# First expert step moved into the query product, and the last value step shared by two engines

**Profile.** The page is one execution under the profiler, slowest core; times in us unless marked ns, Lnnn a source line. Parts: engine busy times, 40 slices in busy tenths (PEclk is TensorE's granted clock), DMA queues, the critical chain, the costliest instruction groups (busy, mean ns, idle before and its releaser), DMA issues.

```text
span 2897.4 us, 36994 instructions
## 1 busy us (share of the span) xinstructions
PE 2427.3 (84%) x13796; PEld 1693.6 (58%) x13796; DVE 1718.9 (59%) x3151; ACT 649.4 (22%) x908; POOL 698.6 (24%) x798
## 2 busy tenths in 40 slices
PE   5899999999999999979867777777777777777777
PEld 2499999999998999969722222223223322222223
DVE  2258669669688554545565555555575755555541
ACT  1142333333323453345310111111001101111100
POOL 3311110110110000000143433333343343333331
PEclk9999999999999999989889999999999999999998
DMA  8978776775766545535699999999999999999995
GB/s 277 342 259 274 233 272 203 228 266 181 253 232 202 166 147 166 162 118 167 238 419 422 422 422 422 422 422 421 422 422 422 388 421 421 422 422 422 422 421 207
DMA packets 209534, 910.31 MB, mean 314 GB/s; under 512 B 18629, under 2 KB 18629, under 8 KB 134149
## 3 DMA queue, kind: packets, MB, share of 16 engines
q0 software_dynamic: 111776, 713.34, 61.2%
q1 hardware_dynamic: 97611, 194.98, 21.1%
HBM read 902.09 MB, written 7.86 MB: 314 GB/s over the span
## 4 chain that ended last, share of the span: by engine, by line
PE 53%; DMA 38%; DVE 5%; issue 3%; POOL 1%; ACT 0%; POOLq 0%; DVEq 0%; SPq 0%; ACTq 0%
DMA vRing<-in_peer_v,idxV 33%; PE ps L565 13%; PE ps L569 12%; PE ps L567 12%; PE ps L798 10%; DMA modRing<-in_w_mod 3%; PE ps L590 2%; DMA uRow<-in_peer_u,idxU 2%; DVE uRow L1659 1%; PE ps L540 1%; DVE acc L1323 1%; DMA raw<-in_w_in 1%; PE ps L501 0%; PE ps L602 0%; DVE wL L1250 0%
## 5 line engine op out<-in xcount | busy, mean ns | idle before, releaser
L798 PE MATMUL ps<-vRing,diag 128*128 128x512 f32 x2304 | 1060.6, 605 | 359.7 <-DMA vRing<-in_peer_v,idxV 331.6
L798 PEld LDWEIGHTS ps<-vRing,diag 128*128 128x128 f32 x2304 | 418.5, 191 | 1000.0 <-issue 893.0
L1659 DVE SCALAR_TENSOR_TENSOR uRow<-uRow,ps 128x2048 f32<-128x2048 f32 x288 | 655.6, 2286 | 514.2 <-DMA uRow<-in_peer_u,idxU 487.6
L565 PE MATMUL ps<-actH,wH 128*128 128x288 f32 x2816 | 850.7, 302 | 26.7 <-DVE actL L1222 17.0
L567 PE MATMUL ps<-actL,wH 128*128 128x288 f32 x2816 | 836.0, 297 | 0.0
L569 PE MATMUL ps<-actH,wL 128*128 128x288 f32 x2816 | 833.1, 296 | 0.0
L1250 DVE TENSOR_TENSOR wL<-raw,wH 128x1024 fp32r<-128x1024 f32 x352 | 429.2, 1224 | 377.8 <-ACT wH L842 376.0
L565 PEld LDWEIGHTS ps<-actH,wH 128*128 128x128 f32 x2816 | 532.9, 189 | 56.2 <-issue 42.3
L569 PEld LDWEIGHTS ps<-actH,wL 128*128 128x128 f32 x2816 | 535.2, 190 | 0.0
L842 ACT ACTIVATE wH<-raw 128x1024 fp32r<-128x1024 f32 x352 | 372.4, 1060 | 723.0 <-PE ps L569 687.6
L567 PEld LDWEIGHTS ps<-actL,wH 128*128 128x128 f32 x2816 | 534.0, 190 | 0.1
(11 more groups left out here) (206 smaller groups left out, 919.5 us busy)
## 6 DMA issues: line engine op xcount, KB each, us to landing
raw<-in_w_in SPq DMA_DIRECT2D x224, 512.0 KB, 4.2
restRing<-in_w_mod POOLq DMA_DIRECT2D x128, 512.0 KB, 5.4
modRing<-in_w_mod POOLq DMA_DIRECT2D x64, 512.0 KB, 8.4
raw<-in_w_b_out SPq DMA_DIRECT2D x32, 512.0 KB, 3.6
raw<-in_w_a_out SPq DMA_DIRECT2D x32, 512.0 KB, 3.6
raw<-in_w_o SPq DMA_DIRECT2D x32, 512.0 KB, 3.6
raw<-in_w_q SPq DMA_DIRECT2D x32, 512.0 KB, 3.8
uRow<-in_peer_u,idxU POOLq DMA_INDIRECT x288, 16.5
```

The costliest lines, as they stand in the source:

```text
L565: nc.tensor.matmul(out, wh, actH[:, kc, :], start=(kc == 0), stop=False, skip_group_check=True)
L798: mm = nc.tensor.matmul(ps[:, 4 + n, :], diag[:, k, :], vRing[:, k % 4, n * 512:(n + 1) * 512], start=(first and k == 0), stop=True, skip_ ...
L1659: V.scalar_tensor_tensor(out=row, in0=row, scalar=1.0, in1=ps[:, 0:4, :].rearrange("p b n -> p (b n)"), op0=ALU.mult, op1=ALU.mult, accum_ ...
```

**Timings so far.**

- median of 3 executions: 2891.51 us (2891.43 to 2900.38)
- profiled execution: 2899.17 us, span 2897.4 us
- mean granted TensorE clock: 0.979 of full
- PE busy: 2427.3 us (84%)
- DVE busy: 1718.9 us (59%)
- chain that ended last: PE 53%, DMA 38%, DVE 5%, issue 3%
- largest DMA queue: 713.34 MB gathered, software queue

**Computes.**

```python
def block(ub):
    q = (ub @ w_q).reshape(PEER_BLOCK, N_PEER_HEADS, 2, D_SUBKEY)
    s = jnp.einsum('thpk,hpnk->thpn', q, sub_keys).astype(jnp.float32)
    v, i = lax.top_k(s, TOPK)
    cand = (v[:, :, 0, :, None] + v[:, :, 1, None, :]).reshape(PEER_BLOCK, N_PEER_HEADS, TOPK * TOPK)
    sc, pos = lax.top_k(cand, TOPK)
    i1 = jnp.take_along_axis(i[:, :, 0], pos // TOPK, axis=-1)
    i2 = jnp.take_along_axis(i[:, :, 1], pos % TOPK, axis=-1)
    eid = (i1 * N_KEYS + i2).reshape(PEER_BLOCK, N_PEER_HEADS * TOPK)
    g = jax.nn.softmax(sc, axis=-1).reshape(PEER_BLOCK, N_PEER_HEADS * TOPK).astype(ub.dtype)
    act = jax.nn.gelu(jnp.einsum('td,tkd->tk', ub, peer_u[eid]), approximate=False)
    return jnp.einsum('tk,tkd->td', g * act, peer_v[eid])
...
u2 = x * (1 + sc2) + sh2
f = _peer(u2.reshape(N * L, D_MODEL), w_q, sub_keys, peer_u, peer_v).reshape(N, L, D_MODEL)
x = _layernorm(ALPHA * x + (1 + g2) * f, ln2_g, ln2_b)
```

**Patch.** Step 0's u rows are gathered into three slots while the query product runs; nine of its 16 dots run inside the product, the other seven right behind it. The fourth slot holds u2 of the first prompt tile meanwhile, which TensorE turns in the product's first group. The scores of the first two heads are formed in the product, and so are the choices for steps 0 and 1. The prompt tiles' u2 is kept in SBUF (`u2First`, `u2Last`), while PSUM banks 0 to 3 take the turns of residuals and gates, now placed among the value rows of step 0; the samples' u2 stays in PSUM. The two LN rows are loaded after those turns. In the last value step TensorE takes the eight odd rows; VectorE adds the eight even rows in a slot of the u ring, and applies gate and residual to that sum; the rows come through a ring of seven, four slots of v and three of u.

```diff
-        g2pRep = at("g2pRep", 106496, [P, NCH, P])
+        g2pRep = at("g2pRep", 3 * R + 8192, [P, NCH, P])
         diag = at("diag", 106496, [P, TOPK, P])
         g2sRep = at("g2sRep", 114688, [P, NCH, TS])
         g2P = at("g2P", 116736, [P, D])
-        lnG = at("lnG", 143360, [P, D])
-        lnB = at("lnB", 151552, [P, D])
+        lnG = at("lnG", R, [P, D])
+        lnB = at("lnB", R + 8192, [P, D])
+        u2First = at("u2First", 143360, [P, D])
+        u2Last = at("u2Last", 151552, [P, D])
...
+        FIRST_RING = 3
+        OVER = [1, 1, 2, -4]
+
+        def first_slot(k):
+
+            return (k + 2) % FIRST_RING
+
+        LAST_RING = 7
+
+        def last_row(k):
+
+            n = k % LAST_RING
+            if n < 4:
+                return vRing[:, n, :], v_in[n], 16 * (4 * (STEPS - 1) + k // LAST_RING + 1)
+            return uRing[n - 3][:, :], u_in[n - 3], 16 * (4 * STEPS + OVER[n - 3] + k // LAST_RING + 1)
...
-            sp.wait_ge(lo_ready, UNITS * (C_OUT + 4 * NG))
+            sp.wait_ge(u2_ready, 3)
...
-            def step(s, par_):
+            def step(s, par_, second=False):
 
                 at_least_apart(pool, idx_ready, s + 1)
                 for k in range(TOPK):
+                    if second and k < FIRST_RING:
+                        pool.wait_ge(dot_done, TOPK + k - 2)
+                    if second and k == FIRST_RING:
+                        pool.wait_ge(u2_taken, 2)
                     gather_u(s, par_, k)
                     if k == 0:
+                        if second:
+                            pool.wait_ge(scores_out, 1 + len(SCORE_ROUNDS))
                         at_least_apart(pool, idxv_ready, s)
                     gather_v(s - 1, 1 - par_, k)
...
             pool.wait_ge(act_lo, 16)
             pool.wait_ge(idx_ready, 1)
             for k in range(TOPK):
-                gather_u(0, 0, k)
-
-            pool.wait_ge(scores_out, 1 + len(SCORE_ROUNDS))
-            step(1, 1)
+                at_least(pool, dot_done, k - FIRST_RING + 1)
+                pool.indirect_dma_start(uRing[first_slot(k)][:, :], None, peer_u,
+                                        bass.IndirectOffsetOnAxis(ap=idxU[:, 0, k:k + 1], axis=0))\
+                    .then_inc(u_in[first_slot(k)], 16)
+
+            step(1, 1, second=True)
...
             pool.wait_ge(idxv_ready, STEPS)
             for k in range(TOPK):
-                gather_v(STEPS - 1, 1, k)
+                slot, landed, n = last_row(k)
+                if k < 4:
+                    pool.wait_ge(v_done, TOPK * (STEPS - 1) + k - 3)
+                elif k < LAST_RING:
+                    pool.wait_ge(dot_done, TOPK * (STEPS - 1) + 10 + k)
+                elif (k - LAST_RING) % 2 == 1:
+                    pool.wait_ge(v_done, TOPK * (STEPS - 1) + (k - LAST_RING) // 2 + 1)
+                else:
+                    pool.wait_ge(v_mixed, (k - LAST_RING) // 2 + 1)
+                pool.indirect_dma_start(slot, None, peer_v,
+                                        bass.IndirectOffsetOnAxis(ap=idxV[:, 1, k:k + 1], axis=0))\
+                    .then_inc(landed, 16)
...
             def first_scores():
 
                 pe.wait_ge(psum_free, C_OUT + 3 * NG + 1)
-                score(0, 0).then_inc(scored, 1)
-
-            product(3, {(1, 5): first_scores, (2, 0): lambda: pe.wait_ge(scores_out, 1)})
-            pe.wait_ge(psum_free, C_OUT + 4 * NG)
-
-            def turn_u2(t):
+                score(0, 0)
+                score(1, 0).then_inc(scored, 1)
+
+            def turn_u2(t, bank):
 
                 for c in range(NCH):
                     src = ybT[:, c, 0:P] if t <= SAMPLES else ybT[:, c, P:2 * P]
-                    last = nc.tensor.transpose(ps[:, c // GC, (c % GC) * P:(c % GC + 1) * P], src, ident[:, :])
+                    last = nc.tensor.transpose(ps[:, bank + c // GC, (c % GC) * P:(c % GC + 1) * P], src, ident[:, :])
                 last.then_inc(u2_ready, 1)
 
-            turn_u2(0)
+            product(3, {(0, 6): lambda: turn_u2(0, 4), (1, 0): lambda: pe.wait_ge(u2_taken, 1),
+                        (1, 1): first_scores, (2, 0): lambda: pe.wait_ge(scores_out, 1)})
+            pe.wait_ge(psum_free, C_OUT + 4 * NG)
 
             for rnd, (first, count) in enumerate(SCORE_ROUNDS):
 
-                pe.wait_ge(scores_out, rnd + 1)
+                if rnd == 2:
+                    pe.wait_ge(scores_out, 2)
                 for s in range(first, first + count):
-                    mm = score(s, 4 + (s - first) // 2)
+                    mm = score(s, 4 * ((rnd + 1) % 2) + (s - first) // 2)
                 mm.then_inc(scored, 1)
+            pe.wait_ge(scores_out, 3)
+            turn_u2(2, 0)
             pe.wait_ge(scores_out, 1 + len(SCORE_ROUNDS))
 
-            pe.wait_ge(affine, 3 * NCH)
-
-            jobs = [(lambda c: xT[:, c, SEQ:N], TS), (lambda c: xT[:, c, 0:P], P),
...
+            jobs = [(lambda c: g2pRep[:, c, :], P), (lambda c: xT[:, c, SEQ:N], TS), (lambda c: xT[:, c, 0:P], P),
+                    (lambda c: xT[:, c, P:2 * P], P), (lambda c: g2sRep[:, c, :], TS)]
+
+            def side_job(n):
+
+                if n == 0:
+                    pe.wait_ge(u2_taken, 3)
                     pe.wait_ge(rep_ready, 2)
-                side(job, m, 4)
-            pe.wait_ge(side_out, 8)
-
-            def add_experts(s, first):
+                    pe.wait_ge(affine, 3 * NCH)
+                else:
+                    pe.wait_ge(side_out, 3 + n)
+                side(*jobs[n], 0)
...
+            def turn_samples():
+                pe.wait_ge(side_out, 8)
+                pe.wait_ge(rep_ready, 3)
+                turn_u2(SAMPLES, 0)
+
+            SIDE_AT = {1: 0, 4: 1, 7: 2, 10: 3, 12: 4}
+
+            def add_experts(s, first, beside=False):
 
                 for k in range(TOPK):
+                    if beside and k in SIDE_AT:
+                        side_job(SIDE_AT[k])
+                    if beside and k == 14:
+                        turn_samples()
                     pe.wait_ge(diag_ready, TOPK * s + k + 1)
                     pe.wait_ge(v_in[k % 4], 16 * (4 * s + k // 4 + 1))
...
                 at_least(pe, f_free, t)
-                add_experts(a, True)
+                add_experts(a, True, beside=(t == 0))
                 if b - a > 1:
                     with pe.Fori(a + 1, b) as s:
                         add_experts(s, False)
                 if t < 2:
-
-                    pe.wait_ge(dot_done, TOPK * (b + 1))
-                    if t + 1 == SAMPLES:
-                        pe.wait_ge(rep_ready, 3)
-                    turn_u2(t + 1)
-                add_experts(b, False)
+                    add_experts(b, False)
+            for k in range(1, TOPK, 2):
+                slot, landed, count = last_row(k)
+                pe.wait_ge(diag_ready, TOPK * (STEPS - 1) + k + 1)
+                pe.wait_ge(landed, count)
+                for n in range(4):
+                    mm = nc.tensor.matmul(ps[:, 4 + n, :], diag[:, k, :], slot[:, n * 512:(n + 1) * 512],
+                                          start=False, stop=True, skip_group_check=True)
+                mm.then_inc(v_done, 1)
...
+            def first_u2():
+                act.wait_ge(u2_ready, 1)
+                nc.scalar.activation(rows(uRing[3][:, :]), ps[:, 4:8, :], ACT.Copy).then_inc(u2_taken, 1)
...
-                        (2, 0): first_scores}, queries)
+                        (1, 1): first_u2, (1, 4): first_scores}, queries)
...
             for rnd, (first, count) in enumerate(SCORE_ROUNDS):
                 act.wait_ge(scored, rnd + 2)
+                bank = 4 * ((rnd + 1) % 2)
                 nc.scalar.activation(
                     scores[:, first:first + count].rearrange("p (b e) s k -> p b (e s k)", e=2),
-                    ps[:, 4:4 + count // 2, :], ACT.Copy).then_inc(scores_out, 1)
+                    ps[:, bank:bank + count // 2, :], ACT.Copy).then_inc(scores_out, 1)
+
+            act.wait_ge(lo_ready, UNITS * (C_OUT + 4 * NG))
+            act.wait_ge(u2_taken, 1)
+            nc.scalar.activation(u2First[:, :], uRing[3][:, :], ACT.Copy).then_inc(u2_taken, 1)
+            act.wait_ge(u2_ready, 2)
+            nc.scalar.activation(rows(u2Last[:, :]), ps[:, 0:4, :], ACT.Copy).then_inc(u2_taken, 1)
...
+            def side_copies():
+
+                side_copy(4, rows(g2P[:, :]), ps[:, 0:4, :])
+                side_copy(5, rows(x1Tok[SAMPLES][:, :]), ps[0:TS, 0:4, :], ALPHA)
+                side_copy(6, rows(x1Tok[0][:, :]), ps[:, 0:4, :], ALPHA)
+                side_copy(7, rows(x1Tok[2][:, :]), ps[:, 0:4, :], ALPHA)
+                side_copy(8, rows(g2S[:, :]), ps[0:TS, 0:4, :])
...
-            act.wait_ge(side_turned, 7)
             for t, (a, b) in enumerate(TILES):
                 step(a, 0, t == 0)
+                if t == 0:
+                    side_copies()
...
-
```

(150 more changed lines are left out.)

**Forecast.** The prediction took the expert steps, about 1453 to 2825 us, as bound by DMA at 422 GB/s. Its terms, 25 - 5 + 3 + 16 - 2 = 37 us of gain, gave 2854 us, range 2842 to 2868.

**After the run.** Run time went down by 1.3%.

| | before | changed |
|---|---|---|
| median | 2894.95 us (2891.43 to 2900.38) | 2860.05 us (2855.51 to 2863.96) |
| ratio | | 0.9871, 95% interval 0.9857 to 0.9886 |
| profiled execution, span | 2897.4 us | 2862.2 us |
| GpSimd busy | 698.6 us | 856.9 us |

Both medians are of four executions. The change saves 34.9 us, 1.3%. A second comparison on another occasion gave 2864.04 us (median of four) against 2896.09 us (median of seven), ratio 0.9882 (0.9863 to 0.9900).

The account below looks back on a forecast made before the run.

Parts of the forecast that it names:

- Start: Between query product and first expert weights: the gather stream would start near 1424 us, not 1452.70, then pause; 25 us gained.
- The two layer norm rows in the full stream: Early expert steps: two LN row loads, 2.49 us each, now fall into the full DMA stream; 5 us lost.
- The change to the last tile: Hole at the last tile's start, DMA share 0.78 for 20 us, holds 4.4 us; u2 in SBUF gains 3.
- The end: Last value step: rows split by eight, DMA then bounds at 2.49 us each; ends 2865 against 2880.7, gaining 16 us.
- The product: Inside the query product: twelve gathers and the dots crowd the weight splits; 2 us lost.
- The strongest way to the other side: Late blocks delay weight splits about 4 us at nine places, turns stall rings 10 us: 2900 us; chance of slower 0.03.

**Why the time fell by 35 us, and what the prediction had of it.**

The main cause: the first weights of the expert steps come 23.45 us behind the query product and not 53.84 us, because the dot products of the first step and the turns (transposes) of residuals and gates no longer stand between them. The stream of GpSimd's gathers, which bounds nearly all that follows at 422 GB/s, so starts about 30 us earlier. The second cause: from its weights to VectorE's last operation the last value step takes 54.5 us instead of 68.5, as VectorE takes half of its rows of `peer_v`. Loads of the layer norm's two rows and a longer product give about 7 us back.

The prediction was 2854 us with 2842 to 2868 as the range; the time is 2860.05 us. It forecast a gain of 37 us and 34.9 were measured; of the 6 us between the times, 3.4 come from the kernel before, whose median is 2894.95 us over four executions and was 2891.51 over the three that it started from. Point by point:

- **Start, predicted 25 us of gain.** The direction and the mechanism held, the size was 30.4 us at the first weights.

  It put the end of the first step's dots near 1425 us, 16 us behind the product, which is seven dots back to back; they ended at 1433.3 us, 19 us behind the product of that trace, as six of the seven waited for their blocks, 7.3 us in all. It charged the stream with a pause behind the first eight blocks, until the weights near 1440 us, and there was none: the weights came at 1437.4 us, and the DMA share is 0.98 between 1430 and 1440 us and 1.01 after that. Its own numbers give none either, as eight blocks of 2.49 us from 1424 us last until 1444; without the pause its term would have been the 28.7 us from 1424 to 1452.7.

  What the prediction did not say is that the gain needs two chains to be shortened together, the dots and the turns. In the changed kernel they end within half a microsecond of each other: the last dot at 1433.3 us, ScalarE's last copy at 1433.8. With all sixteen dots behind the product's last weight split, and the turns still moved, the first weights came 45.3 us behind the product; with the turns put back and nine dots inside it was 47.1 us; with both moved 23.5 us, against 53.8 before. So either part alone brings 8.5 or 6.7 us there, both together 30.4. Two steps on, at weights 2, the same four kernels stand at 212.5, 200.3, 187.1 and 212.4 us: 0, 12 and 25 us of gain, with the cost of the layer norm's rows in the first and the last of these. The scores, which come out 11.3 us behind the product instead of 18.8, stand at the head of ScalarE's chain; what they bring was not tried alone.
- **The two layer norm rows in the full stream, predicted 5 us of loss.** Right: weights 1 to weights 2 took 86.7 us instead of 81.9. When the turns were put back, these rows were loaded at the end of an idle gap and the same stage took 81.5 us. Two tiles of 1.049 MB at 422 GB/s are 5.0 us.
- **The change to the last tile, predicted 3 us of gain from u2 in SBUF.** This step failed: it read the hole wrongly. It gave 3 of the hole's 4.4 us to keeping the last tile's u2 in SBUF, which takes TensorE's turn of u2 away from there. In the kernel before, that turn ends near 2184 us, and the DMA share is 1.02 between 2180 and 2190 us, so it leaves no hole; the hole lies at 2270 to 2280 us, one expert step later. What holds the stream there is the sum of the samples' tile: VectorE's copy of it, TensorE's fold, and VectorE's product with the gate. In VectorE's order the next dot stands behind them, so GpSimd waits for a slot in the ring of `peer_u` rows, and TensorE may not start the next sum either. The change leaves this chain alone.

The timeline of the changed kernel at that place:

```profile
2242.65 2.29 DVE L1778 COPY fin<-ps 128x2048 f32<-128x2048 f32 x1 [1.67 <-PE ps L853]
...
2244.99 3.62 PE L862 MATMUL ps<-fin,fold 128*32 128x512 f32 x8 [2.55 <-DVE fin L1778]
...
2248.65 2.28 DVE L1780 TENSOR_TENSOR fin<-ps,g2S 32x2048 f32<-32x2048 f32 x1 [3.71 <-PE ps L862]
2250.99 17.60 PE L853 MATMUL ps<-vRing,diag 128*128 128x512 f32 x40 [2.37 <-DVE fin L1780]
...
2251.07 2.29 DVE L1760 SCALAR_TENSOR_TENSOR uRow<-uRow,u2Last 128x2048 f32<-128x2048 f32 x1
...
2254.14 2.31 POOL L470 DMA_INDIRECT uRow<-in_peer_u,idxU  x1 [9.98 <-DVE uRow L1760]
```

The gather of `peer_u` rows waits 9.98 us for VectorE's dot, which begins only when the product with the gate is done. TensorE adds no value row from the copy's start until 2250.99 us, and then works 17.6 us without a pause on rows that have piled up.

The same wait was 12.03 us before the change. Of the 2.05 us between them, 1.70 are the fold alone, which took 5.32 us then and 3.62 us now: the granted clock was 0.83 in the window around it then (2260 to 2270 us), partly at the lower of the two levels, 1.2 GHz, and is 1.00 now (2240 to 2250 us). In two other traces the fold took 5.32 us with u2 in SBUF: the changed kernel once more, and the one with none of the first dots among the weight splits. There the wait was 11.68 us. It was 11.68 us too, at the same fold, with the last tile's u2 read from PSUM. The windows of the hole, in the kernel before, with none of the first dots among the weight splits (fold 5.32 us in both), and in the changed kernel (fold 3.62 us):

```profile
2270.00:2280.00 10.00, 7.63 (x19) 3.47 (x19) 9.34 (x8) 0.00 (x0) 3.25 (x2) 1.00 0.55 205
```

```profile
2270.00:2280.00 10.00, 7.63 (x15) 3.17 (x14) 9.30 (x8) 0.00 (x0) 3.28 (x2) 0.83 0.57 220
```

```profile
2250.00:2260.00 10.00, 9.02 (x21) 4.10 (x22) 9.83 (x11) 0.00 (x0) 5.25 (x3) 1.00 0.74 288
```

So the place of u2 brings next to nothing, at most 0.35 us of this wait. From weights 2 to weights 17 the changed kernel is shorter by 1.0 us, but the 1203.3 us of the kernel before lie inside the 1202.0 to 1205.2 us that this stage took over the traces of the changed kernel and its variants. That the chain of the sum is the whole hole is read from the traces; it was not tried by moving it.

- **The end, predicted 16 us of gain.** The mechanism was right: what bounds the last step is not TensorE's 55 us split in half, which would have brought 27, but the 2.49 us for each gathered block. With half the rows left out of the gathers and the same work on both engines, the stage fell from 54.5 to 41.3 us, and with all rows on TensorE it went back to 68.5 us. The size was 13.9 us. The last block was used at 2841.2 us where the prediction's steps give about 2840 us (35.5 us behind the last step's first diagonals), and VectorE's last three passes (the last row, the gate, the residual) end 0.7 us behind TensorE's last row.
- **The product, predicted 2 us of loss.** Measured 2.1 us, but not for the reason given. The prediction named gathers and dots that crowd the weight splits. The product took 112.87 us with nine dots and their gathers among the weight splits and 112.87 us with none of these dots there, so they cost it nothing. What both kernels share is the turn of the first tile's u2 and the scores of a second head inside it; on the chain that ended last they take 1.75 us and 0.45 us of TensorE, which fits, but was not tried.
- **The strongest way to the other side**, 2900 us, was that late blocks stall VectorE inside the product, and that the turns among the value rows stall the rings. Neither happened: in the product one dot waited 0.30 us for its block, and the DMA share is 1.01 to 1.02 from 1440 to 1510 us, where the turns stand.

The errors partly cancel: 5 us more at the start, against 2 us less at the tile's change and 2 us less at the end, and 3 us that the profiled execution of the changed kernel lost ahead of the product. That 34.9 us lie so close to 37 is in part luck.

**What to carry to other kernels.**

When a stage is bound by a stream of transfers, price a change by when the stream starts, what it carries, its holes, and what is left behind its last block. A load put into the full stream cost its bytes here (5 us for 2.1 MB), and next to nothing when it was put into a gap. Before you price a hole, find the wait that ends last in it, and check that the operation you blame stands at that place in the trace. Where two chains stand side by side ahead of the start, moving one alone can bring nothing, so look for the second chain before you judge the first. A split of the last work over two engines is bounded by the transfers that feed them, so compare the time per block of the engine, halved, with that of the transfer (here 3.45 us, halved 1.7, against 2.49).

**What the runs showed of the hardware.**

A gather issued by GpSimd takes longer while VectorE runs a pass with both inputs in SBUF. In the last tile the mean went from 0.94 us, with the dots' second operand in PSUM, to 1.24 us with it in SBUF; behind the product single ones took up to 3.04 us, beside a dot of 2.29 us with both inputs in SBUF, and one in the last tile 4.11 us. The trace of the kernel before has a case of it too: the gather that begins at 2275.97 us takes 2.31 us, while VectorE adds two SBUF tiles until 2277.47 us, and gathers beside dots that read PSUM take 0.94 us.

```profile
2275.20 2.27 DVE L1699 TENSOR_TENSOR fin<-fin,x1Sample 32x2048 f32<-32x2048 f32 x1
2275.97 2.31 POOL L449 DMA_INDIRECT uRow<-in_peer_u,idxU  x1 [12.03 <-DVE uRow L1659]
```

By the Trainium skill, page "SBUF — State Buffer", section "Who interferes with whom", VectorE and GpSimd share a pair of ports, and a VectorE operation with two inputs in SBUF contends with a GpSimd operation that reads SBUF. The traces agree: 1.24 against 0.94 us on average. The same section says of `tensor_tensor` that with both inputs in SBUF it contends with GpSimd's reads; the gather of 2.31 us beside such an addition agrees as well. That the reading of the indices is what waits is a guess; no run here separates it.

It cost no time in the full stream that these runs can tell: GpSimd was busy for only 248 of 500 us, and the stream moved 422 GB/s with the long gathers and with the short ones. What it cost behind the product, where the sixteen dots follow their gathers closely, was not tried.
